# Column one-hots moved from VectorE to GpSimd and ScalarE, and unit loads moved to GpSimd's queue, in a product-key expert stage

### Which function is being tuned?

```python
def _peer(x, w_query, sub_keys, u_emb, v_emb):
    # 8 heads, 128 x 128 = 16384 experts, top 16 per head, 512 tokens of 1024
    def block(xb):
        qh = (xb @ w_query).astype(jnp.float32).reshape(tb, PEER_HEADS, 2, PEER_HALF)
        scores = jnp.einsum('thpc,hpnc->thpn', qh, keys32)
        val, idx = lax.top_k(scores, PEER_TOPK)
        cand = (val[:, :, 0, :, None] + val[:, :, 1, None, :]).reshape(tb, PEER_HEADS, PEER_TOPK * PEER_TOPK)
        cand_id = (idx[:, :, 0, :, None] * N_KEYS + idx[:, :, 1, None, :]).reshape(tb, PEER_HEADS, PEER_TOPK * PEER_TOPK)
        top_s, pos = lax.top_k(cand, PEER_TOPK)
        ids = jnp.take_along_axis(cand_id, pos, axis=-1).reshape(tb, PEER_HEADS * PEER_TOPK)
        gate = jax.nn.softmax(top_s, axis=-1).reshape(tb, PEER_HEADS * PEER_TOPK)
        u = u_emb[ids]
        act = jax.nn.gelu(jnp.einsum('ted,td->te', u, xb).astype(jnp.float32), approximate=False)
        w = (gate * act).astype(xb.dtype)
        return jnp.einsum('te,ted->td', w, v_emb[ids])
```

### Which lines change?

The one-hot columns leave VectorE. GpSimd makes them for even batches (subtract the column index, then compare with zero), ScalarE for odd ones (four Abs of iota minus the index, then a Relu of one minus that); TensorE waits for two more semaphores. The first six row fetches are issued together at tile 15 instead of one per tile. Dot products after tile 120 are spread at 1.5 per tile instead of 2. The loads of the gate table move one tile later, and the loads of the units go from ScalarE's queue to GpSimd's, right behind the gate loads. Weighing the first units and the gate product for the gathered tokens are done after the last hidden tile's work, and the small Gelu comes ahead of the first rounding.

```diff
--- before.py
+++ after.py
@@ -410,7 +410,7 @@
 NSLOT = PH * TOPK
 BY_POOL, TURN = 40, 44
 EXPS = (14, 23, 31, 39)
-IDS_AT, TABLE_AT = 15, NK - 7
+IDS_AT, TABLE_AT = 15, NK - 6
 
 
 def batches_of(n):
@@ -427,7 +427,7 @@
         return 2 * max(0, n - BY_POOL + 2)
     if n <= AHEAD + SPREAD:
         return 20 + batches_of(n - 1).stop
-    return min(NSLOT, 20 + BATCHES + 2 * (n - AHEAD - SPREAD))
+    return 20 + BATCHES + (3 * (n - AHEAD - SPREAD) + 1) // 2
 
 
 def dots_of(n):
@@ -459,7 +459,7 @@
     nb = T // P
     gelu_done, spilled = e.sem("gelu_done"), [e.sem(f"spilled{s}") for s in range(SLOTS)]
     expd, turned = e.sem("gates_exp"), e.sem("gates_turned")
-    hot = e.sem("hot")
+    hot, hot_pool, hot_act = e.sem("hot"), e.sem("hot_pool"), e.sem("hot_act")
     outer, stored, saved = e.sem("outer"), e.sem("stored"), [e.sem(f"saved{x}") for x in range(2)]
     g_in, gel_in = [e.sem(f"g_in{p}") for p in range(2)], [e.sem(f"gel_in{p}") for p in range(SLOTS)]
     weighed, rounded, ready, mixed = (e.sem(n) for n in ("weighed", "w_rounded", "w_ready", "mixed"))
@@ -518,6 +518,10 @@
 
             per, r = LOOP * BATCHES // SPREAD, m % GR
             pe.wait_ge(hot, it * per + (m + 1))
+            if r % 2 == 0:
+                pe.wait_ge(hot_pool, it * per + (m + 2))
+            else:
+                pe.wait_ge(hot_act, it * per + (m + 1))
             pe.wait_ge(stored, it * per + (m + 1))
             for t in range(GT):
                 mm = M(e.ps[:, 4 + m % 4, t * P:(t + 1) * P], tb.cols[:, r, t], tb.rows[:, r, t])
@@ -594,6 +598,15 @@
             act.wait_ge(gelu_done, n + 3)
             act.dma_start(e.htab[n], units[:, n % SLOTS, 0:DT]).then_inc(spilled[n % SLOTS], 16)
 
+        def columns(m):
+
+            act.wait_ge(outer, m + 1)
+            for t in range(GT):
+                off = A_(tb.cols[:, m % GR, t], c["iota"], ACT.Abs, bias=e.colT[:, m * GT + t:m * GT + t + 1], scale=-1.0)
+            off.then_inc(hot_act, 1)
+            act.wait_ge(hot_act, m)
+            A_(tb.cols[:, m % GR], tb.cols[:, m % GR], ACT.Relu, bias=e.one, scale=-1.0).then_inc(hot_act, 1)
+
         def evac(m):
 
             blk = m // BK
@@ -611,10 +624,6 @@
             act.wait_ge(weighed, g + 1)
             act.wait_ge(e.tiles_used, base + NK + g + 3)
             A_(mb.wh[:, g % 2], unit_in[:, g % SLOTS], ACT.Copy).then_inc(rounded, 1)
-
-        def load_units(g):
-            act.wait_ge(spilled[g % SLOTS], 16 * (g // SLOTS + 2))
-            act.dma_start(unit_in[:, g % SLOTS], e.htab[g]).then_inc(gel_in[g % SLOTS], 16)
 
         hi(act, 1)
         mine.at(act, "left")
@@ -637,26 +646,21 @@
                         cp = A_(y[:, b * P:(b + 1) * P], e.ps[:, 4 + b, j * P:(j + 1) * P], ACT.Copy)
                     cp.then_inc(turned, 1)
                 act.wait_ge(turned, 2 * OWN)
+            if TURN <= n < TURN + 4:
+                columns(2 * (n - TURN) + 1)
             for m in batches_of(n):
                 evac(m)
-            if n == TABLE_AT + 1:
-                act.wait_ge(outer, BATCHES + GR)
-                for s in range(2):
-                    act.wait_ge(saved[s], 16 * (NBLK // 2 + 1))
-                for g in range(SLOTS):
-                    load_units(g)
+                if m % 2 and m + GR < BATCHES:
+                    columns(m + GR)
         spill(NK - 1)
-        round_w(0)
         act.wait_ge(rows_used, NSLOT)
         mine.at(act, "gelu")
         A_(own.dots, own.dots, ACT.Gelu).then_inc(mine.sem, 1)
+        round_w(0)
         for g in range(NK - 1):
             if g + 2 < NK:
                 hi(act, NK + g + 2)
             round_w(g + 1)
-            if g < NK - SLOTS:
-                act.wait_ge(ready, g + 1)
-                load_units(g + SLOTS)
 
     def pool_program(pool):
         pool.wait_ge(e.lo_done, base)
@@ -672,34 +676,61 @@
             nc.gpsimd.indirect_dma_start(own.rows[b], None, (u_rows, v_rows)[part],
                                          bass.IndirectOffsetOnAxis(ap=ids[:, i:i + 1], axis=0)).then_inc(rows_in[b], 16)
 
+        def columns(m):
+
+            pool.wait_ge(outer, m + 1)
+            if m:
+                pool.wait_ge(hot_pool, m)
+            nc.gpsimd.tensor_tensor(tb.cols[:, m % GR], c["iota"].unsqueeze(1).broadcast_to([P, GT, P]),
+                                    e.colT[:, m * GT:(m + 1) * GT].unsqueeze(2).broadcast_to([P, GT, P]),
+                                    ALU.subtract).then_inc(hot_pool, 1)
+            pool.wait_ge(hot_pool, m + 1)
+            nc.gpsimd.tensor_scalar(tb.cols[:, m % GR], tb.cols[:, m % GR], 0.0, None,
+                                    ALU.is_equal).then_inc(hot_pool, 1)
+
         def load_gates(q):
             src = e.gtab.rearrange("b j n -> j b n")[:, :, q * GQ * GB:(q + 1) * GQ * GB]
             pool.dma_start(mb.g[:, q % 2].rearrange("p b i t -> p b (i t)"), src).then_inc(g_in[q % 2], 16)
+
+        def load_units(g):
+            pool.wait_ge(spilled[g % SLOTS], 16 * (g // SLOTS + 2))
+            pool.dma_start(unit_in[:, g % SLOTS], e.htab[g]).then_inc(gel_in[g % SLOTS], 16)
 
         for n in range(BY_POOL):
             lo(pool, nc.gpsimd, n)
             if n == IDS_AT:
                 mine.at(pool, "gelu")
-            if IDS_AT <= n < IDS_AT + len(own.rows):
-                fetch(n - IDS_AT)
+                for s in range(len(own.rows)):
+                    fetch(s)
         for n in range(BY_POOL - 1, NK):
             for s in dots_of(n - 1):
                 fetch(s + len(own.rows))
+            if n == TURN:
+                pool.wait_ge(turned, 2 * OWN)
+            if TURN <= n < TURN + 4:
+                columns(2 * (n - TURN))
+            for m in batches_of(n):
+                if m % 2 == 0 and m + GR < BATCHES:
+                    columns(m + GR)
             if n == TABLE_AT:
                 pool.wait_ge(outer, BATCHES + GR)
                 for s in range(2):
                     pool.wait_ge(saved[s], 16 * (NBLK // 2 + 1))
                 for q in range(2):
                     load_gates(q)
+                for g in range(SLOTS):
+                    load_units(g)
         for s in dots_of(NK - 1):
             fetch(s + len(own.rows))
         for g in range(NK):
             for s in mixes_of(g - 1):
                 if s + len(own.rows) < NSLOT:
                     fetch(NSLOT + s + len(own.rows))
-            if g % GQ == GQ - 1 and g // GQ + 2 < NK // GQ:
+            if g < NK - SLOTS:
                 pool.wait_ge(ready, g + 1)
-                load_gates(g // GQ + 2)
+                load_units(g + SLOTS)
+                if g % GQ == GQ - 1 and g // GQ + 2 < NK // GQ:
+                    load_gates(g // GQ + 2)
 
     def dve_program(dve):
         def sums(y, v, rows, cols):
@@ -807,8 +838,6 @@
             for t in range(GT):
                 col = slice(m * GT + t, m * GT + t + 1)
                 oh = V.tensor_scalar(tb.rows[:, r, t], c["iota"], e.rowT[:, col], e.gateT[:, col], ALU.is_equal, ALU.mult)
-            oh = V.tensor_tensor(tb.cols[:, r], c["iota"].unsqueeze(1).broadcast_to([P, GT, P]),
-                                 e.colT[:, m * GT:(m + 1) * GT].unsqueeze(2).broadcast_to([P, GT, P]), ALU.is_equal)
             oh.then_inc(hot, 1)
 
         def block(s):
@@ -831,18 +860,6 @@
                 dve.wait_ge(rows_used, NSLOT + s)
                 ins = V.scalar_tensor_tensor(out=own.acc, in0=y, scalar=w, in1=own.acc, op0=ALU.mult, op1=ALU.add)
             ins.then_inc(rows_used, 1)
-
-        def weigh(g):
-            q = g // GQ
-            dve.wait_ge(g_in[q % 2], 16 * (q // 2 + 1))
-            dve.wait_ge(gel_in[g % SLOTS], 16 * (g // SLOTS + 1))
-            y = unit_in[:, g % SLOTS].rearrange("p (b t) -> p b t", t=GB)
-            V.tensor_tensor(y, y, mb.g[:, q % 2, :, g % GQ], ALU.mult).then_inc(weighed, 1)
-
-        def rest(g):
-            dve.wait_ge(rounded, g + 1)
-            V.tensor_tensor(mb.wl[:, g % 2], unit_in[:, g % SLOTS], mb.wh[:, g % 2].bitcast(F32),
-                            ALU.subtract).then_inc(ready, 1)
 
         for turn in range(nb - 1):
             softmax(turn)
@@ -857,18 +874,28 @@
                 hots(m)
             for s in dots_of(n):
                 dot(s)
-            if n == NK - 3:
-                weigh(0)
-
+
+        def weigh(g):
+            q = g // GQ
+            dve.wait_ge(g_in[q % 2], 16 * (q // 2 + 1))
+            dve.wait_ge(gel_in[g % SLOTS], 16 * (g // SLOTS + 1))
+            y = unit_in[:, g % SLOTS].rearrange("p (b t) -> p b t", t=GB)
+            V.tensor_tensor(y, y, mb.g[:, q % 2, :, g % GQ], ALU.mult).then_inc(weighed, 1)
+
+        def rest(g):
+            dve.wait_ge(rounded, g + 1)
+            V.tensor_tensor(mb.wl[:, g % 2], unit_in[:, g % SLOTS], mb.wh[:, g % 2].bitcast(F32),
+                            ALU.subtract).then_inc(ready, 1)
+
+        weigh(0)
+        mine.at(dve, "gate")
```

(4 more changed lines are left out.)

### What did one profiled run look like?

The page is one execution under the profiler, slowest core; times in us unless marked ns, Lnnn a source line. Parts: engine busy times, 40 slices in busy tenths (PEclk is TensorE's granted clock), DMA queues, the critical chain, the costliest instruction groups (busy, mean ns, idle before and its releaser), DMA issues. The chain is left out here.

```text
span 3211.1 us, 49554 instructions
## 1 busy us (share of the span) xinstructions
PE 3120.4 (97%) x19273; PEld 2871.9 (89%) x19273; DVE 1985.5 (62%) x3624; ACT 1156.7 (36%) x1652; POOL 606.6 (19%) x420
## 2 busy tenths in 40 slices
PE   8999899999999989999999999999999899999999
PEld 8976689999999989999999999898897798768886
DVE  7334489999999768888874323354454565554243
ACT  4234423445555433333333222322233343243232
POOL 0010205763333423333310001101000000201011
PEclk9989999999999999999999999999999899999999
DMA  4210224689999999999962322222222000223231
GB/s 153 80 38 1 79 73 140 203 297 337 331 331 331 339 331 345 362 354 354 357 220 89 105 77 98 76 83 99 82 79 63 4 1 1 92 72 117 80 98 66
DMA packets 159377, 516.98 MB, mean 161 GB/s; under 512 B 18160, under 2 KB 51056, under 8 KB 155888
## 3 DMA queue, kind: packets, MB, share of 16 engines
q1 hardware_dynamic: 75632, 279.93, 25.7%
q0 software_dynamic: 43264, 159.40, 14.0%
q10 hardware_dynamic: 40320, 75.52, 6.4%
HBM read 462.35 MB, written 52.43 MB: 160 GB/s over the span
## 5 line engine op out<-in xcount | busy, mean ns | idle before, releaser
L185 DVE TENSOR_TENSOR w_lo<-ring,w_hi 128x1024 fp32r<-128x1024 f32 (+2 forms) x157 | 205.9, 1312 | 551.8 <-ACT w_hi L179 551.8
L179 ACT ACTIVATE w_hi<-ring 128x1024 fp32r<-128x1024 f32 (+2 forms) x170 | 190.0, 1118 | 437.2 <-PE ps L245 363.6
L245 PE MATMUL ps<-f_hn_hi,w_hi 128*128 128x264 f32 (+1 forms) x1056 | 280.6, 320 | 9.1 <-DVE f_hn_lo L912 8.3
L245 PE MATMUL ps<-f_hn_lo,w_hi 128*128 128x264 f32 (+1 forms) x1056 | 279.9, 320 | 0.0
L245 PE MATMUL ps<-f_hn_hi,w_lo 128*128 128x264 f32 (+1 forms) x1056 | 279.7, 320 | 0.0
L485 ACT ACTIVATE w_hi<-ring 128x1024 fp32r<-128x1024 f32 x170 | 180.4, 1061 | 234.4 <-PE ps L540 220.8
L513 PE MATMUL ps<-hn_hi,w_hi 128*128 128x384 f32 x680 | 232.6, 342 | 9.7 <-DVE w_lo L489 8.8
L489 DVE TENSOR_TENSOR w_lo<-ring,w_hi 128x1024 fp32r<-128x1024 f32 x144 | 176.4, 1225 | 99.3 <-ACT w_hi L485 76.5
L540 PE MATMUL ps<-units_hi,w_hi 128*128 128x384 f32 x680 | 227.2, 334 | 2.2 <-DVE units_lo L844 2.2
L513 PE MATMUL ps<-hn_lo,w_hi 128*128 128x384 f32 x680 | 228.2, 336 | 0.0
L513 PE MATMUL ps<-hn_hi,w_lo 128*128 128x384 f32 x680 | 228.2, 336 | 0.0
(11 more groups left out here) (472 smaller groups left out, 8032.5 us busy)
## 6 DMA issues: line engine op xcount, KB each, us to landing
ring<-in_w_uv SPq DMA_DIRECT2D x256, 512.0 KB
ring<-in_f_up SPq DMA_DIRECT2D x88, 512.0 KB
expert_units<-scratch ACTq DMA_DIRECT2D x128, 192.0 KB
gate_table<-peer ACTq DMA_DIRECT2D x24, 1024.0 KB, 5.7
peer<-gate_table POOLq DMA_DIRECT2D x16, 1536.0 KB
peer<-expert_units ACTq DMA_DIRECT2D x128, 192.0 KB
ring<-in_w_in SPq DMA_DIRECT2D x29, 512.0 KB
ring<-in_w_late SPq DMA_DIRECT2D x25, 512.0 KB
```

The lines of the kernel that those rows point to most:

```text
L179: self.nc.scalar.activation(self.h[:, self.slot(k), 0:self.cols], e.ring[:, self.ring(k), 0:self.cols], ACT.Copy).then_inc(e.hi_done, 1)
L185: self.nc.vector.tensor_tensor(self.l[:, self.slot(k), 0:self.cols], e.ring[:, self.ring(k), 0:self.cols], self.h[:, self.slot(k), 0:self. ...
L245: mm = nc.tensor.matmul(e.ps[:, bank + hf, 0:tokens.width], lhsT[:, wt.slot(k), col], rhs(part, c)[:, cut], start=(c == 0 and j == 0), sto ...
```

### How fast was the old version?

| | before |
|---|---|
| median of three runs | 3209.67 us (3209.65 to 3212.91) |
| profiled execution | 3212.91 us, span 3211.1 us |
| TensorE matmul / weight load busy | 3120.4 us (97%) / 2871.9 us (89%) |
| VectorE busy | 1985.5 us (62%) |
| ScalarE busy | 1156.7 us (36%) |
| GpSimd busy | 606.6 us (19%) |
| DMA over the span | 516.98 MB, 161 GB/s mean |

### What happened to the run time?

Slower: a run takes 0.99% more time than it did.

The changed kernel takes 3238.74 us (median; 3233.95 to 3245.5) against 3209.66 us before: ratio 1.0099, 95% interval 1.0079 to 1.0118. It is slower by 29 us, about 1%, and outside the forecast range of 3194 to 3230 us.

A forecast was written before the change was run, and what follows sets the result against it. TensorE was taken to bound the expert stage, with the DMA engines also holding the path between the halves. Relieving VectorE and the fetch burst counted 0, the change between halves 4 us back: 3210 - 4 = 3206 us, range 3194 to 3230.

The forecast's parts named there:

- the strongest rival: Mixing half: unit loads queue behind 1.5 MB gate loads; 14 hold TensorE 1.5 us each, about 3228 us; slower overall 0.27.
- 4 us back of about 14: Change from hidden to mixing half: fewer dots after the tables shorten waits for late rows; 4 of about 14 us regained.
- the first rounded units: Change between halves: a TensorE wait of 2.2 us, counted within the about 14 us that could be shortened.
- The burst of six row fetches: Six fetches in one burst: delay GpSimd's subtraction about as much as the present spacing does, counted 0.
- VectorE relieved of 66 us: Table loop: 96 comparisons of 684 ns leave VectorE, about 66 us busy time; none ends TensorE's wait, counted 0.
- the estimates of GpSimd's and ScalarE's load: Table loop: GpSimd about 3.9 us a tile, under TensorE's 5.3; ScalarE gets about 1.2 more onto roughly 3.

### Why was the prediction wrong?

I forecast 3206 us, 3194 to 3230, with chance 0.27 for slower; the kernel took 3239 us. The main cause was in the text, but as the strongest rival and not in the sum.

**Main cause: the unit loads stand behind the gate loads in one queue.** In the mixing half each tile needs a 192 KB tile of hidden units, whose load is issued less than three tiles of 4.15 us before VectorE weighs it (multiplies it by the gates); every eighth tile a gate load of 1.5 MB is issued as well. Before, the units went through ScalarE's queue and the gates through GpSimd's. In the changed kernel both are GpSimd's, as are the fetches of gathered rows (128 rows of 4 KB, 512 KB). The trace shows one round (start us, us, engine, line, operation; L693 is a gate load, L697 a unit load, L883 the weighing):

```profile
1280.32 0.57 POOL L697 DMA_DIRECT2D peer<-expert_units  x1
1280.86 1.47 POOL L693 DMA_DIRECT2D peer<-gate_table  x1
1284.07 1.35 POOL L676 DMA_INDIRECT rows<-in_w_uv,own_v_ids  x1 [1.74 <-DVE own_acc L861]
1285.73 1.27 POOL L676 DMA_INDIRECT rows<-in_w_uv,own_v_ids  x1 [0.30 <-issue]
1286.98 0.62 POOL L697 DMA_DIRECT2D peer<-expert_units  x1
...
1300.30 0.56 DVE L883 TENSOR_TENSOR peer<-peer 128x384 f32<-128x384 f32 x1 [4.67 <-DMA peer<-expert_units]
```

VectorE was ready for the unit tile 8.7 us after its issue (1300.30 - 4.67 - 1286.98) and had to wait 4.7 us more. The DMA issues in short windows give the times from issue to landing (last number, us): first the unit load just ahead of the gate load and the gate load itself (1280 to 1282 us), then the unit loads behind it (1286.5 to 1287.5 us, 1288 to 1290 us, 1292 to 1294 us, 1296 to 1298 us, then 1304 to 1312 us):

```profile
peer<-expert_units POOLq DMA_DIRECT2D x1, 192.0 KB, 5.4
peer<-gate_table POOLq DMA_DIRECT2D x1, 1536.0 KB, 13.6
...
peer<-expert_units POOLq DMA_DIRECT2D x1, 192.0 KB, 13.2
...
peer<-expert_units POOLq DMA_DIRECT2D x1, 192.0 KB, 13.1
...
peer<-expert_units POOLq DMA_DIRECT2D x1, 192.0 KB, 11.2
...
peer<-expert_units POOLq DMA_DIRECT2D x1, 192.0 KB, 8.9
...
peer<-expert_units POOLq DMA_DIRECT2D x2, 192.0 KB, 4.2
```

The unit tile issued half a us ahead of the gate load landed after 5.4 us. The first one behind it, with two row fetches in between, took 13.2 us and landed at 1300.2 us, after the gate load (1294.5 us); when the queue has emptied a unit load takes 4.2 us. VectorE then waits (14 times, 41.4 us, the first unit tile behind each gate load), and on eight occasions longer than the work that TensorE still has prepared. TensorE lost 20.4 us in this half: 14.0 us are shown as waits, 3.1 to 3.8 us of each 100 us from 1300 to 1600 us pass without a matmul, and the granted clock was 0.98 over 1300 to 1400 and 1400 to 1500 us, 1.00 before.

Three kernels show that it is this pair in one queue, against 3206.6 us for the kernel before in the same series. With the unit loads put back on ScalarE's queue the changed kernel took 3214.3 us; with the unit loads alone moved in the old kernel it took 3225.5 us (1.0065, 1.0043 to 1.0086); with the units left where the change puts them and the 14 later gate loads moved to ScalarE's queue it took 3217.0 us, and in these two repaired kernels the mixing half lost nothing. The last of them rules out that GpSimd's later issue, its queue as such, or the DMA engines' full load makes the loss alone: the lead of the unit tiles was the same (11.1 and 8.7 us by turns), the DMA engines as busy (0.99), and those with the short lead landed after 9.0 to 10.2 us instead of 11.3 to 14.0 us.

The Trainium skill states in "DMA: Bandwidth & Descriptors", section "Two DMAs through the same engine are not ordered", that within one queue of one DMA engine descriptors start in order, and in "Queues, rings and completion order" that an engine alternates between the queues that have work. The landing times of 13.2 and 4.2 us agree with the first, the run with the gate loads on another queue with both.

**The step that failed.** The sum counted 0 for the moved unit loads; measured were 20.4 us in the mixing half. I held 14 holds of TensorE at 1.5 us, 3228 us in all, for the strongest way to end slower, and gave it too small a chance. That the total of such a guess (14 x 1.5 = 21 us) meets the 20.4 us is partly luck: TensorE waited eight times and not 14, 14.0 us in all, and the rest came on top. The profile of the kernel before spoke for the loss. The DMA engines were busy 99% in the mixing half, so there was little to catch up with, and by the order of the code a unit load is issued at most three tiles, 12.5 us, before the weighing. This lead was not compared with what stands in front. As an estimate: GpSimd's queue took 51% of the DMA engines' time from 1200 to 1600 us before the change, so half of 350 GB/s; the gate load takes 9 us at that, two row fetches 6 us, and the unit tile 1 us. Issued 6 us behind the gate load it would land 10 us after its issue, where 4.2 us is what it takes with nothing in front. Measured were 13.2 us to landing in the round shown, 11.3 to 14.0 us over the 14, against a lead of 8.7 or 11.1 us.

**The change between the halves.** I counted 4 us back of about 14, as fewer dot products were left after the tables. Measured: 2.6 us lost. (The 2.2 us of the 14 that I gave to the first rounded units were TensorE's wait for the rest of these units, which VectorE takes.) The last gathered rows are still issued behind 3 MB of gate loads, and now behind four unit tiles too: issued at 1113.74 us, the first was used at 1138.15 us (before: 1109.92 and 1131.14 us). They were needed one to two tiles later and came 7 us later. With the unit loads put back on their queue this step was 0.4 us instead of 2.6; with only the 14 later gate loads moved away, so that these four unit tiles still stand there, it was 2.3 us. So the unit loads are most of it; no net gain came from spreading the dot products even then.

**The burst of six row fetches.** I counted 0 for issuing the first six fetches together at tile 15. In the three kernels that have the burst (the changed one, the one with the units put back, the one with the later gates on another queue) 3.8 to 3.9 us are lost here, in the two without it nothing. TensorE's waits for the subtraction with which GpSimd makes the rest of a weight tile were these in the hidden half, first in the changed kernel, then in the one before:

```profile
PE ps L513 <- POOL w_lo L489: 4.7, 1, 4.7
...
PE ps L513 <- POOL unit_lo L489: 1.7, 1, 1.7
PE ps L513 <- POOL w_lo L489: 1.0, 1, 1.0
```

The 40 us around them, in the same order (after GpSimd's column come the granted clock, the DMA share and GB/s):

```profile
550.00:590.00 40.00, 35.34 (x192) 35.03 (x191) 39.27 (x133) 14.79 (x19) 32.05 (x15) 0.91 0.66 231
...
550.00:590.00 40.00, 37.52 (x215) 36.88 (x214) 39.41 (x91) 16.80 (x23) 33.56 (x13) 1.00 0.61 198
```

I had set the total of the waits against each other and left out that one wait, longer than before, also costs clock. No run moved the burst alone, but no other part of the change acts as early as this tile.

**VectorE relieved of 66 us.** That TensorE would gain nothing was right: the loop keeps its 32.1 us for six tiles, and the estimates of GpSimd's and ScalarE's load hold (34.8 of 50 us for GpSimd, 3.7 us a tile against 3.9; ScalarE went from 27.09 to 37.77 of 50 us, 1.1 us a tile against 1.2). But VectorE was not relieved at all, 47.61 of 50 us instead of 45.15. The one-hot rows that stayed went from a mean of 352 to 567 ns. All instances of that line from 800 to 1000 us in the changed kernel (ns min/median/max):

```profile
L840 DVE TENSOR_SCALAR peer<-const_tab,turned x199: 329/337/1819, 799.5 to 999.0; 128x128 f32<-128x128 f32 x199
```

Most are as fast as before (median 337 ns, before 341, longest 432); the long ones stand beside GpSimd's new operations. One of them, and the subtraction of GpSimd (1.05 us from 728.80) that ran beside it:

```profile
L840 DVE TENSOR_SCALAR peer<-const_tab,turned x1: 1819/1819/1819, 728.1 to 728.1; 128x128 f32<-128x128 f32 x1
L684 POOL TENSOR_TENSOR peer<-const_tab,turned x1: 1048/1048/1048, 728.8 to 728.8; 128x512 f32<-128x512 f32 x1
```

It ended 0.1 us after the subtraction. Of the 380 one-hot rows from 690 to 1090 us 45 took over 1 us (before: none), and each of them ended 0.1 us after a subtraction of GpSimd. The Trainium skill states in "SBUF — State Buffer", section "Who interferes with whom", that VectorE and GpSimd share a port pair which one of them holds for a whole instruction, `tensor_scalar` among those that can take it. The ends of the 45 long operations agree.

So the move also cost the start of the loop, where TensorE now waits for the rows of VectorE (the kernel before has no such wait):

```profile
PE ps L527 <- DVE peer L840: 2.4, 3, 0.9
```

These 2.4 us are a part of the 4.1 us lost there; the rest is not resolved. With the columns alone moved, 3.8 us were lost there and the kernel took 3212.4 us (1.0012, 1.0001 to 1.0023).

Together: 3.8 (burst) + 4.1 (start of the table loop) + 2.6 (between the halves) + 20.4 (mixing half) = 30.9 us by the traces, 29 us by the medians.

### What carries over to other kernels?

Before a load changes queues, compare two times: how far ahead it is asked for, and how long everything that can stand in front of it there takes to go through. Here that was one 1.5 MB load and two 512 KB fetches, and the large load alone took 13.6 us with the DMA engines nearly full, against a lead of 8.7 to 11.1 us. In such a kernel small loads with little lead and big bursts belong on different queues; it did not matter which of the two was moved away. Busy time moved from VectorE to GpSimd may not be taken off VectorE: here 66 us were moved and VectorE was busy 9 us longer. Look at the longest instances of the operations that stay, and not at the mean alone.

### What did the runs show of the hardware that was not expected?

- A short operation of VectorE (128x128, 337 ns in the median) took up to 1819 ns beside GpSimd operations and ended 0.1 us after one of them. Most two-input operations of 1.2 us on VectorE kept their time (mean 1219 ns before, 1230 ns after, from 500 to 1000 us), but four of them near the start of the table loop, from 695 to 716 us, took 1.6 to 2.1 us beside GpSimd's new operations, and three of GpSimd's comparisons there took 2.36 us instead of 1.51.
- Which engine issued a 1.5 MB load, with the same bytes and the DMA engines equally full (0.99 of their time with the gates on the other queue, 0.99 before), decided over 20 us of the kernel, through the 192 KB loads behind it. A unit load took 4.2 us with the queue empty, 9.0 to 10.2 us beside a gate load on another queue, and 11.3 to 14.0 us behind one in its own.
